# A decoder block whose attention value product takes the values as stationary operand and leaves transposed outputs

## What was changed

Each step now scales the probabilities by the reciprocal sums on VectorE, before their transposes (`prob_ok`). The value product has the 64 value columns stationary, in column tile 0 for two heads and column tile 1 for the other two, and moves 256 columns of transposed probabilities; its output has head dimensions on the partitions and is copied as it is. The transposes after the last step are gone: ScalarE (`take_mixed`) and VectorE (`mixed_remainders`) split the outputs from SBUF, three quarters of them inside the last unit, the rest in the first branch unit. The reduction of the modulation sums runs behind the second branch chunk, the load of `x1` is issued later, and TensorE's loop over units is unrolled. Cut to its core:

```diff
-            with pe.Fori(0, N_UNITS_GATE) as u:
+            for u in range(N_UNITS_GATE):
...
-                    pe.wait_ge(exp_ok, a + 1)
+                    pe.wait_ge(prob_ok, a + 1)
                     for kt in range(t + 1):
                         for r in range(GQ):
-                            mm = nc.tensor.transpose(bank[4 + kt][:, r * P:(r + 1) * P],
+                            o = (r % 2 * 2 + r // 2) * P
+                            mm = nc.tensor.transpose(bank[4 + kt][:, o:o + P],
                                                      prob[:, r * SEQ + kt * P:r * SEQ + (kt + 1) * P], ident[:, :])
...
-                    v_cols = bass.ds(u * HD + VA, HD) if swa else slice(VB, VB + HD)
-                    for r in range(GQ):
-                        for kt in range(t + 1):
-                            o = kt * GQ * P + r * P
-                            mm = nc.tensor.matmul(bank[7][:, r * HD:(r + 1) * HD], probT[:, o:o + P],
-                                                  proj[:, kt, v_cols], start=(kt == 0), stop=(kt == t))
+                    v0 = VA + u * HD if swa else VB
+                    v_cols = slice(v0, v0 + HD)
+                    for kt in range(t + 1):
+                        for odd in range(2):
+                            o = kt * GQ * P + odd * 2 * P
+                            mm = nc.tensor.matmul(bank[7][odd * HD:(odd + 1) * HD, 0:2 * P], proj[:, kt, v_cols],
+                                                  probT[:, o:o + 2 * P], start=(kt == 0), stop=(kt == t))
                     mm.then_inc(o_bank, 1)
...
-            pe.wait_ge(o_out, CREDIT + ATT_STEPS)
-            transposes(0, outputs_of)
-
-            pe.wait_ge(ada_used, CREDIT + 2 * ADA_SECTION)
-            reduce_to_columns(ada_b, 7, 0)
-            pe.wait_ge(t_out, 8)
+            pe.wait_ge(t_out, 4)
             for nu in range(4):
                 if nu == 2:
+                    pe.wait_ge(t_out, 8)
...
                 for k in range(8):
                     chunk(K_BRANCH + 8 * nu, BRANCH0 + nu, k, GW, lhs0=8 * (nu // 2), nk=8)
+                    if nu == 0 and k == 1:
+                        pe.wait_ge(o_out, CREDIT + ATT_STEPS)
+                        pe.wait_ge(ada_used, CREDIT + 2 * ADA_SECTION)
+                        reduce_to_columns(ada_b, 7, 0)
...
+            def take_mixed(n):
+
+                k, o = 4 * (n // 2), (QA, QA + 512, QB, QB + 512)[n // 2]
+                nc.scalar.activation(hT_hi[:, k:k + 4, (n % 2) * P:(n % 2 + 1) * P],
+                                     proj[:, n % 2, o:o + 512].rearrange("p (j s) -> p j s", j=4), ACT.Copy
+                                     ).then_inc(t_hi, 1)
...
+                    if last and s:
+                        act.wait_ge(split_used, CREDIT + K_BRANCH - KC + 4 * s)
+                        if s == 2:
+                            act.wait_ge(o_out, CREDIT + ATT_STEPS - 2)
+                        for n in (2 * s - 2, 2 * s - 1):
+                            take_mixed(n)
...
-            take_transposes(0)
-
-            for t in range(NT):
-                act.dma_start(x1[:, t, :], x_v[:, t, :]).then_inc(in_x1, 16)
             for i in range(4 * 8):
+                if i == 10:
+                    act.wait_ge(t_out, 8)
+                    for t in range(NT):
+                        act.dma_start(x1[:, t, :], x_v[:, t, :]).then_inc(in_x1, 16)
                 round_dense(K_BRANCH, LEAD + i)
-            take_transposes(8)
+                if i == 2:
+                    act.wait_ge(o_out, CREDIT + ATT_STEPS)
+                    for n in (6, 7):
+                        take_mixed(n)
+            take_merged()
...
+            def mixed_remainders(n0, n1):
+
+                for n in range(n0, n1):
+                    ve.wait_ge(t_hi, n + 1)
+                    k, o = 4 * (n // 2), (QA, QA + 512, QB, QB + 512)[n // 2]
+                    part_ = (slice(None), slice(k, k + 4), slice((n % 2) * P, (n % 2 + 1) * P))
+                    v_.tensor_tensor(hT_lo[part_], proj[:, n % 2, o:o + 512].rearrange("p (j s) -> p j s", j=4),
+                                     hT_hi[part_].bitcast(F32), ALU.subtract).then_inc(t_out, 1)
...
                     sum_half(base + 4 * s)
-                    remainder_att(4 * s + LEAD + 1)
-                    sum_half(base + 4 * s + 1)
-                    remainder_att(4 * s + LEAD + 2)
                     ve.wait_ge(exp_ok, a + 1)
...
-                    add(v_.reciprocal(sm[:, 6, :], sm[:, 5 if swa else 2, :]))
+                    v_.reciprocal(sm[:, 6, :], sm[:, 5 if swa else 2, :]).then_inc(sum_ok, 1)
+                    ve.wait_ge(sum_ok, a + 1)
+                    v_.tensor_tensor(p, p, sm[:, 6, :].unsqueeze(2).broadcast_to([P, GQ, nk]), ALU.mult
+                                     ).then_inc(prob_ok, 1)
+                    remainder_att(4 * s + LEAD + 1)
+                    if u == N_UNITS_GATE - 1 and s:
+                        mixed_remainders(2 * s - 2, 2 * s)
+                    sum_half(base + 4 * s + 1)
+                    remainder_att(4 * s + LEAD + 2)
                     remainder_att(4 * s + LEAD + 3)
 
-                    wait()
                     ve.wait_ge(o_bank, a + 1)
-                    v_.tensor_tensor(heads_of(s), bank[7][:, 0:GQ * HD].rearrange("p (h d) -> p h d", d=HD),
-                                     sm[:, 6, :].unsqueeze(2).broadcast_to([P, GQ, HD]), ALU.mult).then_inc(o_out, 1)
+                    o = (QA if s < 2 else QB) + u * GQ * HD
+                    v_.tensor_copy(proj[:, t, o:o + GQ * HD], bank[7][:, 0:2 * P]).then_inc(o_out, 1)
...
-            take_transposes(0)
-
-            ve.wait_ge(ada_red, 2)
-            v_.scalar_tensor_tensor(out=cols[:, C_A2, :], in0=bank[7][:, 0:KC], scalar=1.0, in1=cols[:, C_LN2, :],
-                                    op0=ALU.add, op1=ALU.mult).then_inc(ada_done, 1)
...
+                    if nu == 0 and i == 2:
+                        ve.wait_ge(ada_red, 2)
+                        v_.scalar_tensor_tensor(out=cols[:, C_A2, :], in0=bank[7][:, 0:KC], scalar=1.0,
+                                                in1=cols[:, C_LN2, :], op0=ALU.add, op1=ALU.mult).then_inc(ada_done, 1)
+                        mixed_remainders(6, 8)
```

More of the change, by code:

```diff
@@ L240, in decoder_block @@
             sem, ("kT_bank", "kT_out", "k_norm", "keys_ok", "head_sq", "qk_ms", "qT_bank", "qT_out"))
-        s_bank, relu_out, relu_used, max_ok, exp_ok = map(
-            sem, ("s_bank", "relu_out", "relu_used", "max_ok", "exp_ok"))
+        s_bank, relu_out, relu_used, max_ok, exp_ok, sum_ok, prob_ok = map(
+            sem, ("s_bank", "relu_out", "relu_used", "max_ok", "exp_ok", "sum_ok", "prob_ok"))
         pT_bank, pT_out, o_bank, o_out = map(sem, ("pT_bank", "pT_out", "o_bank", "o_out"))
@@ L464, in load_quad @@
                         elif s == 0 and e == 0:
-                            sp.wait_ge(t_bank, 16)
+                            sp.wait_ge(t_bank, 8)
                         elif s == 1:
@@ L790, in _, with merged_transposed @@
+                    v_cols = slice(v0, v0 + HD)
[4 more added lines that the diff above has]
+                                                  probT[:, o:o + 2 * P], start=(kt == 0), stop=(kt == t))
                     mm.then_inc(o_bank, 1)
-            def transposes(first, source):
+            def merged_transposed():
@@ L794, in transposes @@
                 for n in range(8):
-                    if first + n >= 3:
-                        pe.wait_ge(t_out, first + n - 2)
+                    pe.wait_ge(merged, 4 if n < 4 else 8)
+                    if n >= 3:
+                        pe.wait_ge(t_out, 8 + n - 2)
                     for m in range(4):
-                        mm = nc.tensor.transpose(bank[4 + (first + n) % 3][:, m * P:(m + 1) * P], source(n, m),
-                                                 ident[:, :])
+                        mm = nc.tensor.transpose(bank[4 + (8 + n) % 3][:, m * P:(m + 1) * P],
+                                                 chunk_cols(gates[:, n % 2, 0:D], n // 2, m), ident[:, :])
@@ L819, in _ @@
                     chunk(K_BRANCH + 8 * nu, BRANCH0 + nu, k, GW, lhs0=8 * (nu // 2), nk=8)
[L821 to L826, removed]
+                    if nu == 0 and k == 1:
+                        pe.wait_ge(o_out, CREDIT + ATT_STEPS)
+                        pe.wait_ge(ada_used, CREDIT + 2 * ADA_SECTION)
+                        reduce_to_columns(ada_b, 7, 0)
+            merged_transposed()
             pe.wait_ge(t_out, 16)
@@ L1229, in _, with attention_unit @@
             take_unit(N_UNITS_PROJ, gate_tanh(0, GW // 2))
-            with act.Fori(0, N_UNITS_GATE) as u:
+            def take_mixed(n):
[3 more added lines that the diff above has]
+                                     ).then_inc(t_hi, 1)
+            def attention_unit(u, last):
                 base = u * KC + K_ATT
@@ L1262, in _, with take_merged @@
```

(41 more changed lines are left out.)

## The program it belongs to

```
mod = silu(c) @ w_ada + b_ada                 # six sections of 2048: shift, scale, gate, twice
h = rms_norm(x) * (1 + sc1) + sh1
proj = h @ w_in                               # queries, keys, values, indexer, two gates of 2048
oa = sliding_window_attention(...)            # 16 heads of 64, 4 key/value heads, learned sinks
ob = sparse_attention(...)                    # 16 heads of 64, one shared key/value head, top 64 keys
  # both: p = exp(s - m) / sum;  o = p @ v
merged = sigmoid(ga) * (oa @ w_branch_a) + sigmoid(gb) * (ob @ w_branch_b)
x = x + gt1 * (merged @ w_out)
h = rms_norm(x) * (1 + sc2) + sh2
x = x + gt2 * hierarchical_moe(h)             # 4 groups of 8 experts, width 512, weights read whole
```

## The kernel as it stood

| what | value |
|---|---|
| median of 3 runs | 1713.94 us (1712.23 to 1714.09) |
| profiled execution, its own time | 1715.51 us |
| span of its profile | 1713.8 us |
| mean granted TensorE clock | 0.925 |
| TensorE (PE) busy | 1395.1 us, 81% |
| VectorE (DVE) busy | 656.6 us, 38% |
| ScalarE (ACT) busy | 367.1 us, 21% |
| chain that ended last | PE 47%, DMA 32%, DVE 3%, ACT 2% |
| attention steps on TensorE | about 341 to 520 us |
| mixture of experts | from about 755 us to the end, DMA engines 99% busy at 415 GB/s |

### Its profile

How to read it: one execution, slowest core, us unless ns; L and a number is a source line. 1 busy time by engine, 2 the same in 40 slices (tenths; PEclk the granted TensorE clock), 3 DMA queues, 4 the chain that set the end, 5 groups by cost and what they waited for, 6 DMA issues and landing times.

```text
span 1713.8 us, 18657 instructions
## 1 busy us (share of the span) xinstructions
PE 1395.1 (81%) x7208; PEld 785.6 (46%) x7208; DVE 656.6 (38%) x962; ACT 367.1 (21%) x659; POOL 35.5 (2%) x72
## 2 busy tenths in 40 slices
PE   4998899999999989978767767777777677677766
PEld 2567799899998867752212212212122122122111
DVE  3336897878886888850001001111010010011101
ACT  2223455455554333320100100100001001001000
POOL 1001000200000000000000000000000000000000
PEclk8999999999998989988989989889888998898999
DMA  9996995567667968968999999999999999999998
GB/s 356 394 361 238 348 316 214 181 213 245 222 227 253 335 238 307 339 269 369 425 424 425 423 426 423 425 425 424 420 425 426 424 426 424 426 425 422 425 413 316
DMA packets 133811, 609.14 MB, mean 355 GB/s; under 512 B 17512, under 2 KB 17512, under 8 KB 86124
## 3 DMA queue, kind: packets, MB, share of 16 engines
q1 hardware_dynamic: 126280, 603.66, 88.7%
q10 hardware_dynamic: 7464, 4.56, 0.9%
HBM read 606.08 MB, written 2.10 MB: 355 GB/s over the span
## 4 chain that ended last, share of the span: by engine, by line
PE 47%; DMA 32%; DVE 3%; ACT 2%; SPq 2%; issue 2%; ACTq 0%; POOL 0%; DVEq 0%
DMA arena<-in_w_gate_up 19%; DMA arena<-in_w_up 11%; PE bank L942 8%; PE bank L601 8%; PE bank L603 7%; PE bank L602 7%; PE bank L973 4%; PE bank L894 3%; PE bank L991 3%; DMA arena<-in_w_down 2%; SPq L445 2%; ACT arena L1321 1%; PE bank L639 1%; PE bank L788 1%; PE bank L586 1%
## 5 line engine op out<-in xcount | busy, mean ns | idle before, releaser
L942 PE MATMUL bank<-arena 128*32 128x512 f32 x2048 | 396.7, 707 | 172.5 <-DMA arena<-in_w_gate_up 91.7
L942 PEld LDWEIGHTS bank<-arena 128*32 128x32 f32 x2048 | 86.7, 125 | 473.2 <-DMA arena<-in_w_gate_up 167.7
L601 PE MATMUL bank<-w_hi,hT_hi 128*128 128x512 f32 (+2 forms) x768 | 286.3, 373 | 8.2 <-DVE kT L1750 2.8
L602 PE MATMUL bank<-w_hi,hT_lo 128*128 128x512 f32 (+2 forms) x768 | 278.0, 362 | 0.0
L603 PE MATMUL bank<-w_lo,hT_hi 128*128 128x512 f32 (+2 forms) x768 | 278.0, 362 | 0.0
L1081 ACT ACTIVATE w_hi<-arena 128x1024 fp32r<-128x1024 f32 (+2 forms) x192 | 180.1, 947 | 244.0 <-PE bank L603 240.1
L1374 DVE TENSOR_TENSOR w_lo<-arena,w_hi 128x1024 fp32r<-128x1024 f32 (+2 forms) x192 | 207.7, 1082 | 62.6 <-ACT w_hi L1081 61.7
L973 PE MATMUL bank<-arena 128*32 128x512 f32 x896 | 147.1, 700 | 44.1 <-DMA arena<-in_w_down 38.0
L1386 DVE SCALAR_TENSOR_TENSOR arena<-arena,cond 128x1024 f32<-128x1024 f32 x128 | 163.7, 1279 | 14.2 <-DMA arena<-in_w_ada 13.9
L601 PEld LDWEIGHTS bank<-w_hi,hT_hi 128*128 128x128 f32 x768 | 146.5, 191 | 29.9 <-issue 8.2
L602 PEld LDWEIGHTS bank<-w_hi,hT_lo 128*128 128x128 f32 x768 | 146.8, 191 | 13.1 <-issue 0.2
(11 more groups left out here) (206 smaller groups left out, 1002.6 us busy)
## 6 DMA issues: line engine op xcount, KB each, us to landing
arena<-in_w_gate_up SPq DMA_DIRECT2D x128, 1024.0 KB, 19.7
arena<-in_w_up SPq DMA_DIRECT2D x128, 1024.0 KB, 21.3
arena<-in_w_down SPq DMA_DIRECT2D x128, 1024.0 KB, 19.4
arena<-in_w_ada SPq DMA_DIRECT2D x128, 512.0 KB, 5.8
arena<-in_w_in SPq DMA_DIRECT2D x48, 768.0 KB, 5.9
arena<-in_w_ada SPq DMA_DIRECT2D x32, 1024.0 KB, 9.7
arena<-in_w_in SPq DMA_DIRECT2D x24, 752.0 KB, 6.3
arena<-in_w_out SPq DMA_DIRECT2D x16, 1024.0 KB, 7.7
```

The source lines that it names most:

```text
L601: nc.tensor.matmul(out, hi, w_hi[:, s, cols_], start=start, stop=False)
L602: nc.tensor.matmul(out, lo, w_hi[:, s, cols_], start=False, stop=False)
L942: mm = nc.tensor.matmul(bank[b][e * CAP:(e + 1) * CAP, :], hG[:, 4 * c_ + j, o:o + CAP], piece_slot[s % ROWS][:, e, j * FE:(j + 1) * FE], ...
```

## Forecast, written ahead of the run

TensorE was taken to bound attention (busy 70.42 of 70.80 us), with savings there reaching the end in full. Terms 10.3 + 5.8 + 2 - 5 = 13 us saved gave 1701 us, range 1694 to 1709 us.

## Timing with the edit

New time over old: 0.9968, so close to no change.

The kernel with the change takes 1708.72 us (median of 8 runs), the kernel before on the same chips 1713.38 us (8 runs): ratio 0.9968, 95% interval 0.9955 to 0.9982, so 3 to 8 us less. The forecast was 13 us less.

The account below looks back on a forecast made before the run.

Parts of the forecast that it names:

- The product itself: Value product of each attention step, turned round: 1.0 us over two key tiles, 0.55 us over one, if column tiles overlap.
- 10.3 us saved by it on the chain: Eight pairs of attention steps: value products fall from 22.7 to 12.4 us, and the saving reaches the end in full.
- 3 us given back to the multiplication: Attention steps: waits because VectorE has little room and multiplies between exponentials and transposes; 3 us lost.
- 2 us for the splits in the last unit: Last attention unit: splitting the outputs inside it was taken to cost 2 us.
- 5.3 us were forecast: Attention steps with the last product: 10.3 us saved, less 3 us for waits and 2 us for splits.
- 5.8 us for the gap behind the last step: Behind the last step: of 13.2 us, 5.8 us of transposes and handing over goes; the 7.36 us reduction stays.
- 2 us for the clock: First branch chunks: without the gap the clock should stay at the higher level, saving about 2 us more.
- 7.8 us were forecast: Stretch behind the last step: 5.8 us for the removed gap plus 2 us for the clock.

## Looking back

### Why the kernel got faster, and why by less than half of what was forecast

The kernel got faster, 1708.72 us against 1713.38 us, because the stretch from the last value product to the first branch output fell from 39.4 to 32.2 us (from 39.1 to 32.6 us in the mean of three and four profiles). The main cause is the order of the work there: the attention outputs are split inside the last unit and beside the first branch chunks, and the reduction of the modulation sums runs behind two of these chunks, so that TensorE multiplies for 5.7 us where it had waited and transposed. Shown: with the splits and the reduction put back in line, all else of the change kept and the transposes still left out, the stretch took 39.4 us again and the kernel 1715.5 us, 0.23% more than before. So leaving out the transposes gives nothing by itself in this stretch; whether the kernel before could have had the same overlap, with its transposes woven into the last unit, was not tried. Point by point, by the forecast's terms:

**The product itself, right.** It was to take 1.0 us over two key tiles and 0.55 us over one; it took 1.08 and 0.58 us, against 2.00 and 0.84 us. The two column tiles overlap: their records start in pairs, 0.01 us apart, and are 0.38 to 0.43 us long. The Trainium skill lists this swap of stationary and moving operand, with two column tiles, for a moving width of 64 (TensorEngine Tiling (Array Packing), section "When to Use Tiling"); the trace agrees, with eight matmuls of 64 moving columns at 2.00 us against four of 256 at 1.08 us.

**10.3 us saved by it on the chain: the step that failed.** The forecast took the product's whole shortening as saved in every step. With the multiplication of the probabilities left out, so that the turned product was measured without its cost on VectorE, the attention steps up to the start of the last product were 5.8 us shorter, where the measured shortenings of the 15 products in them sum to 8.5 us. With the 0.9 us of the last product that is 6.7 of the 10.3 us forecast; 0.9 us of the difference is the size of the product, 2.7 us the waits behind it. (The unrolled loop and the plain copy of the outputs are in these figures too.) In the last step of each unit the long product had covered ScalarE's emptying of four banks and VectorE's handing over of the next queries; the interval from that step's product to the next one was 12.11 us before and 12.14 us with the short one. TensorE then waited 0.33 us for the banks and 0.26 us for the queries, where it had waited for neither; this is read from the timelines, and no run relieved either. The rows showed TensorE busy for 99% of the stage, and that was read as a bound everywhere; but behind a unit's last product two other engines were nearly as late.

**3 us given back to the multiplication: right.** A unit of four steps took 46.6 us with it and 45.8 us without, 3.2 us over four units. The reason was right too, VectorE is nearly full (42.4 of 46.6 us): with another of its instructions in each step cut from 1024 to 64 columns, and the multiplication left in its place, the unit took 45.9 us. Added to the kernel before, with VectorE's new order but not the turned product, it cost 0.5 us a unit.

**2 us for the splits in the last unit: too high.** With them moved out of it the steps took 188.36 instead of 189.11 us, so they cost 0.75 us, and without the multiplication they cost nothing. Together the attention steps gave 5.8 - 3.2 - 0.75, about 1.8 us, which is what the trace shows, and 2.7 us with the last product, where 5.3 us were forecast.

**5.8 us for the gap behind the last step: right in size; 2 us for the clock: not found.** The stretch is 7.2 us shorter, of which 0.9 us is the last product itself, so 6.3 us where 7.8 us were forecast; by the means of several profiles it is 5.6 us. The gap did not vanish but was filled: from the start of the last product to the reduction it is still 7.1 us (8.0 us before), and two chunks of branch products run in them. The clock was forecast to stay up once the gap was gone, and it didn't: TensorE was busy for 5.66 of the 5.70 us ahead of the reduction, and the granted clock was still 0.79 in the reduction and 0.53 for 3.9 us behind it (0.52 for 5.6 us before), in products that then take nearly twice as long (0.43 against 0.23 us). The shorter stretch at the lower level isn't the change's either: it lasted 5.3, 5.3 and 3.6 us in three profiles with the order of before, and 3.6, 4.0, 4.8 and 5.7 us in four with the order of the change.

**The later load of x1: not in the forecast at all.** The change issues it in the second branch unit, 28 us later than before. There its 2 MB run beside the modulation weights; VectorE waited 2.6 us for those (not at all in that unit before), and the unit took 24.1 instead of 22.5 us. With the load issued about 20 us earlier, all else of the change kept, the unit took 22.5 us and the kernel 1704.4 us (0.9934 of the kernel before on the same chip, where the change has 0.9968). With the later load alone in the kernel before, that unit took 24.6 us, the next one 24.1 us, and the kernel 0.13% more. So the late load is shown to cost 1.6 to 2.2 us in its unit. The Trainium skill says that transfers started by different engines run on the same 16 DMA engines and interleave (DMA: Bandwidth & Descriptors, section "Issuing engines are not separate DMA queues"). The trace agrees: the load is issued by ScalarE, the weights by SyncE, and the DMA share in that unit went from 0.92 to 0.95 with the rate from 329 to 373 GB/s.

**What stays open.** Attention, the stretch behind it and the second branch unit sum to -1.8 - 7.2 + 1.6 = -7.4 us, or -6.7 us with the mean of that stretch; the medians differ by 4.7 us, the ratio's interval is 3 to 8 us. The output product and the experts behind them vary by some 4 us from one execution to the next, which is as much as the difference in question. From the last branch unit to the output product the three profiles without the turned product took 61.0 to 63.8 us, the five with it 63.2 to 65.2 us; whether something of the change costs time there was not tried. The earlier load of x1 gained about 6 us on the change (2 to 9 us, an estimate from the two intervals) where its unit shows 1.6 us.

### What to carry to other kernels

A shorter instruction on the busiest engine is worth its shortening only in the steps where nothing else is nearly as late: look, for each step, at what the instruction behind it would wait for if the engine came there earlier. Work moved to an engine that is busy 80% of a stage isn't free, and one engine's share over the stage doesn't show in which step it arrives late. Work that stands alone between two stages is worth most where other work can run in its place: here that gave more than the shorter product. And whatever a change shifts in passing (here a load by 28 us) belongs in the sum: what does it run beside at its new place, and who waits for that?

### What was unexpected of the hardware

The granted clock fell to its lower level in the reduction, whose matmul records move one column each while TensorE counts as busy for the whole of it, though TensorE had been busy at a clock of 1.00 right before. Kernel after, timeline, then windows of the reduction and of what follows it:

```profile
525.11 7.40 PE L586 MATMUL bank<-ones,arena 128*128 128x1 f32 x32
```

```profile
525.20:532.40 7.20, 7.20 (x34) 7.20 (x32) 4.50 (x5) 2.10 (x3) 0.00 (x0) 0.79 1.00 399
532.50:536.40 3.90, 3.90 (x11) 3.09 (x11) 1.38 (x3) 0.00 (x0) 1.81 (x1) 0.53 0.88 349
```

It also fell behind a wait of 2.47 us, to 0.55 for 3.8 us (the kernel before with the later load), and behind one of 1.98 us (the changed kernel with the splits in line), but not behind one of 2.19 us (the changed kernel without the multiplication) or of 1.86 us (the changed kernel). So the length of the last wait alone doesn't tell, in these traces, whether the clock falls. Where it fell, a DMA wait of 2.9 us on VectorE cost 2.2 us in its own unit and 1.6 us in the next.
